# Scores of two heads at once in block two, and the query norm as the exponential's scale in block one

**Profile.** One profiled execution on the slowest core, in us unless ns is written; L12 is line 12 of the kernel. 1 busy time (PEld: TensorE's weight loads), 2 busy tenths in 40 slices (PEclk: granted clock), 3 DMA queues, 4 the chain that ended last, 5 costly groups with the idle time before them and its releaser, 6 DMA issues.

```text
span 1821.3 us, 24694 instructions
## 1 busy us (share of the span) xinstructions
PE 1788.1 (98%) x9943; PEld 1540.6 (85%) x9943; DVE 1105.9 (61%) x1316; ACT 813.5 (45%) x1135; POOL 157.3 (9%) x164
## 2 busy tenths in 40 slices
PE   7999999999999999999999999999999999999997
PEld 7999768888798788888888898888888888888886
DVE  4545755455566466567776556665665666666666
ACT  5334555544453544444444444344444444434443
POOL 0104465000000023000000000000000000000000
PEclk9999999999999999999999999999999999999998
DMA  9554433365486544565565556555555555555552
GB/s 323 186 174 139 139 116 130 125 207 187 139 256 190 156 139 139 162 185 182 188 185 186 186 184 208 190 194 189 189 184 184 186 194 186 193 186 184 185 186 91
DMA packets 253949, 324.67 MB, mean 178 GB/s; under 512 B 6048, under 2 KB 189984, under 8 KB 253344
## 3 DMA queue, kind: packets, MB, share of 16 engines
q1 hardware_dynamic: 251616, 320.31, 54.2%
q10 hardware_dynamic: 2256, 3.28, 0.5%
HBM read 321.47 MB, written 2.10 MB: 178 GB/s over the span
## 4 chain that ended last, share of the span: by engine, by line
issue 63%; PE 28%; POOL 5%; DMA 1%; ACT 1%; DVE 1%; SPq 0%; POOLq 0%; DVEq 0%
PE acc L528 4%; PE acc L488 4%; PE acc L490 4%; PE acc L489 4%; PE acc L529 2%; PE acc L516 2%; PE acc L517 2%; PE acc L515 2%; DMA raw<-w_in 1%; POOL ybuf L1983 1%; PE aux L650 1%; PE scores L616 1%; POOL tmp L1961 1%; POOL alibi L1974 1%; PE acc L502 0%
## 5 line engine op out<-in xcount | busy, mean ns | idle before, releaser
L1390 DVE TENSOR_TENSOR wlo<-raw,whi 128x1024 fp32r<-128x1024 f32 x591 | 736.0, 1246 | 590.0 <-ACT whi L1021 588.8
L1021 ACT ACTIVATE whi<-raw 128x1024 fp32r<-128x1024 f32 x591 | 625.5, 1060 | 763.8 <-PE acc L529 451.8
L528 PE MATMUL acc<-hboth,whi 128*128 128x512 f32 x2176 | 770.0, 399 | 0.0
L529 PE MATMUL acc<-hboth,wlo 128*128 128x256 f32 x2176 | 609.2, 280 | 0.0
L528 PEld LDWEIGHTS acc<-hboth,whi 128*128 128x128 f32 x2176 | 408.7, 188 | 101.9 <-issue 3.3
L529 PEld LDWEIGHTS acc<-hboth,wlo 128*128 128x128 f32 x2176 | 410.5, 189 | 0.4
L488 PE MATMUL acc<-whi,fhi 128*128 128x512 f32 x352 | 137.2, 390 | 0.0
L490 PE MATMUL acc<-whi,flo 128*128 128x512 f32 x352 | 137.1, 389 | 0.0
L489 PE MATMUL acc<-wlo,fhi 128*128 128x512 f32 x352 | 137.0, 389 | 0.0
L515 PE MATMUL acc<-xboth,whi 128*128 128x272 f32 x320 | 93.4, 292 | 6.3 <-DVE wlo L1390 6.3
L516 PE MATMUL acc<-xboth,whi 128*128 128x272 f32 x320 | 93.3, 292 | 0.0
(11 more groups left out here) (258 smaller groups left out, 2352.4 us busy)
## 6 DMA issues: line engine op xcount, KB each, us to landing
raw<-w_in SPq DMA_DIRECT2D x115, 1024.0 KB, 5.5
raw<-w_gate_up SPq DMA_DIRECT2D x88, 1024.0 KB, 5.0
raw<-w_down SPq DMA_DIRECT2D x44, 1024.0 KB, 5.1
raw<-w_out SPq DMA_DIRECT2D x32, 1024.0 KB, 5.1
raw<-w_branch_a SPq DMA_DIRECT2D x8, 1024.0 KB, 5.7
raw<-w_branch_b SPq DMA_DIRECT2D x8, 1024.0 KB, 5.7
xres<-x SPq DMA_DIRECT2D x1, 2048.0 KB, 16.4
bias<-rel_rows ACTq DMA_DIRECT2D x2, 1024.0 KB, 8.3
```

What stands on the lines that cost most here:

```text
L528: nc.tensor.matmul(o.rearrange("p (s t) -> p s t", t=TOK), hi, both[:, :, kt, 0:TOK], start=kt == 0, stop=False)
L529: done = nc.tensor.matmul(o[:, 0:TOK], lo, both[:, 0, kt, 0:TOK], start=False, stop=kt == tiles - 1)
L1021: nc.scalar.activation(whi[:, j % 4], raw[:, j // 2, 2 * (j % 2):2 * (j % 2) + 2, :], ACT.Copy).then_inc(hi_ready, 1)
L1390: nc.vector.tensor_tensor(wlo[:, j % 4], raw[:, j // 2, 2 * (j % 2):2 * (j % 2) + 2, :], whi[:, j % 4].bitcast(F32), ALU.subtract).then_in ...
```

**Old kernel.**

| what | before |
|---|---|
| median of 3 runs | 1819.62 us (1819.14 to 1824.45) |
| the profiled execution, its span | 1823.38 us, 1821.3 us |
| TensorE matmuls busy | 1788.1 us (98%) |
| VectorE, ScalarE, GpSimd busy | 1105.9, 813.5, 157.3 us |
| DMA queue of the weights, share of 16 engines | 54.2% |
| mean granted TensorE clock | 0.992 |
| 240 to 265 us (block one's "a" queries): TensorE busy, clock | 20.66 of 25.00 us, 0.95 |
| 597 to 720 us (block two's attention): TensorE busy, clock | 123.00 of 123.00 us, 1.00 |

**Computes.**

```python
def gqa_axial_mixer(qa, ka, va, q_g, k_g, ang_row, ang_col, pos):        # block one
    q = axial_rope(rmsnorm(heads_first(qa, A_HEADS, HEAD_DIM), q_g), ang_row, ang_col)
    k = axial_rope(rmsnorm(heads_first(ka, A_KV_HEADS, HEAD_DIM), k_g), ang_row, ang_col)
    ...
        s = jnp.einsum('bkgqd,bksd->bkgqs', qs[0], k).astype(jnp.float32) * scale   # 1/sqrt(128)
        p = jax.nn.softmax(s, axis=-1)

def chunked_rel_attention(q, k, v, rel_bias):                            # block two
    ...
    s = jnp.einsum('bnihd,bnjhd->bhnij', qc, kb).astype(jnp.float32) * scale
    ...
    s = s + bias[None, :, None]
    p = jax.nn.softmax(s, axis=-1).astype(v.dtype)
    o = jnp.einsum('bhnij,bnjhd->bnihd', p, vb)
```

**Modification.** Block two: for every second item TensorE issues the scores of two heads (the even head on rows 0 to 63, the odd one on rows 64 to 127), alternating between the halves; each head has one bank with both query tiles in it (128 and 256 keys), instead of one bank for each query tile. Nothing is issued at the odd items. Block one: the "a" queries are rotated without their norm factor. GpSimd computes the factor, with the 1/sqrt(128) in it, after both rotations of a half; VectorE multiplies the negated maximum by it, and ScalarE takes it as the scale of the exponential. The rotations wait for the eviction at their start and for the sums of squares only before the last instruction, and stand at piece 2 and 4 of the block instead of 3 and 4.

```diff
@@ -266,6 +266,16 @@
         sbank = [ctx.enter_context(nc.psum_tensor(f"scores{i}", [P, CW], F32)) for i in range(2)]
         aux = [ctx.enter_context(nc.psum_tensor(f"aux{i}", [P, CW], F32)) for i in range(2)]
 
+        def scores2(n, i):
+
+            return sbank[n % 2][:, 0:P] if i == 0 else sbank[n % 2][:, P:P + TOK]
+
+        def q_scale(n):
+
+            h = n - 16
+            r = 3 + 2 * (h // 4)
+            return rss[:, r:r + 2, h % 4]
+
         def pslot(n):
 
             if n < ITEMS1 and n % 3 == 2:
@@ -316,7 +326,7 @@
         rbc_ready = sem("rbc_ready")
         scores_ready, biased, negmax, exped, probs = sem("scores_ready"), sem("biased"), sem("negmax"), sem("exped"), sem("probs")
         pt_ready, osq, ovar, attended, y_scaled = sem("pt_ready"), sem("osq"), sem("ovar"), sem("attended"), sem("y_scaled")
-        alibi_ready, rope_squares, roped = sem("alibi_ready"), sem("rope_squares"), sem("roped")
+        alibi_ready, rope_squares, roped, q_rstd = sem("alibi_ready"), sem("rope_squares"), sem("roped"), sem("q_rstd")
         qk_taken = sem("qk_taken")
         silu_a, gated = sem("silu_a"), sem("gated")
 
@@ -595,6 +605,8 @@
                     pe.wait_ge(turned, TURNED[((2, 1), (6, "scaled"))[n // 8]])
                 if n in (ITEMS1, ITEMS1 + 8):
                     pe.wait_ge(turned, TURNED[Q_W2 + 2 + (n - ITEMS1) // 8, "scaled"])
+                if n > ITEMS1 and n % 2:
+                    return
                 if n:
 
                     pe.wait_ge(*((exped, n) if is_a(n - 1) else (biased, n if n <= 16 else n - 8)))
@@ -609,12 +621,15 @@
                         done = nc.tensor.matmul(sbank[i][:, 0:KEYS], qta[:, h, i * P:(i + 1) * P],
                                                 kta[:, h // 4, :], start=True, stop=True)
                 else:
-                    h = n - ITEMS1
-                    r = slice(64 * (h % 2), 64 * (h % 2) + 64)
+                    pair_of = (n - ITEMS1) // 2
                     for i in range(TT):
                         keys = P * (i + 1)
-                        done = nc.tensor.matmul(sbank[i][:, 0:keys], q2t[r, h // 2, i * P:(i + 1) * P],
-                                                k2t[r, h // 2, 0:keys], start=True, stop=True)
+                        for h in range(2):
+                            r = slice(64 * h, 64 * h + 64)
+                            done = nc.tensor.matmul(scores2(h, i), q2t[r, pair_of, i * P:(i + 1) * P],
+                                                    k2t[r, pair_of, 0:keys], start=True, stop=True)
+                            if (i, h) == (1, 0):
+                                done.then_inc(scores_ready, 1)
                 done.then_inc(scores_ready, 1)
 
             def transpose_probs(n):
@@ -1070,7 +1085,7 @@
                         keys = KEYS if n < ITEMS1 else P * (i + 1)
                         e = pslot(n)[:, i, 0:keys]
                         done = nc.scalar.activation(e, sbank[i][:, 0:KEYS] if is_a(n) else e, ACT.Exp,
-                                                    bias=sm[:, n, i:i + 1], scale=SCALE_A if is_a(n) else 1.0,
+                                                    bias=sm[:, n, i:i + 1], scale=q_scale(n)[:, i:i + 1] if is_a(n) else 1.0,
                                                     accum_out=sm[:, n, 2 + i:3 + i])
                     done.then_inc(exped, 1)
 
@@ -1432,14 +1447,19 @@
                         else:
                             keys = P * (i + 1)
                             bias = bias2[:, n - ITEMS1, TOK - keys:TOK]
-                        done = nc.vector.tensor_tensor_reduce(pslot(n)[:, i, 0:keys], sbank[i][:, 0:keys], bias, 1.0, -3e38,
+                        scored = sbank[i][:, 0:keys] if is_b(n) else scores2(n, i)
+                        done = nc.vector.tensor_tensor_reduce(pslot(n)[:, i, 0:keys], scored, bias, 1.0, -3e38,
                                                               ALU.add, ALU.max, mx[:, i:i + 1])
                         if i == 0:
                             s = chain.step(done)
                     done.then_inc(biased, 1)
                     chain.after(s)
                     dve.wait_ge(biased, n + 1 if is_b(n) else n - 7)
-                nc.vector.tensor_scalar(mx, mx, -SCALE_A if is_a(n) else -1.0, None, ALU.mult).then_inc(negmax, 1)
+                if is_a(n):
+                    dve.wait_ge(q_rstd, (n - 16) // 4 + 1)
+                    nc.vector.scalar_tensor_tensor(mx, mx, -1.0, q_scale(n), ALU.mult, ALU.mult).then_inc(negmax, 1)
+                else:
+                    nc.vector.tensor_scalar(mx, mx, -1.0, None, ALU.mult).then_inc(negmax, 1)
 
             rinv_step = {}
 
@@ -1935,16 +1955,29 @@
                 shape = v.shape[1]
                 return nc.gpsimd.tensor_tensor(v, v, half[0:v.shape[0], 0:shape], ALU.pow)
 
+            def query_factors(half_q):
+
+                r = 3 + 2 * half_q
+                pool.wait_ge(rope_squares, r + 2)
+                rs = rss[:, r:r + 2, :].rearrange("p r h -> p (r h)")
+                chain.after(chain.step(nc.gpsimd.tensor_scalar(rs, rs, HD * EPS, None, ALU.add)))
+                rsqrt(rs).then_inc(q_rstd, 1)
+
             def rotate(r, src, rows, heads, table):
 
-                pool.wait_ge(rope_squares, r + 1)
+                queries = r >= 3
+                if queries:
+                    pool.wait_ge(evicted, EVICTED[7 + (r - 3) // 2])
+                else:
+                    pool.wait_ge(rope_squares, r + 1)
                 if r == 0:
                     pool.wait_ge(rope_tables, 1)
                 if r:
                     pool.wait_ge(roped, r)
                 rs = rss[0:rows, r, 0:heads]
-                chain.after(chain.step(nc.gpsimd.tensor_scalar(rs, rs, 1.0 / HD, EPS, ALU.mult, ALU.add)))
-                chain.step(rsqrt(rs))
+                if not queries:
+                    chain.after(chain.step(nc.gpsimd.tensor_scalar(rs, rs, 1.0 / HD, EPS, ALU.mult, ALU.add)))
+                    chain.step(rsqrt(rs))
                 w = heads * HD
                 cos, sin = rope[0:rows, table[0], :], rope[0:rows, table[1], :]
                 t0, t1 = tmp[0:rows, 0, 0:w], tmp[0:rows, 1, 0:w]
@@ -1961,6 +1994,10 @@
                         s = chain.step(nc.gpsimd.tensor_tensor(dims(t1[:, at:at + 32], [HD, heads], [1, 32]), dims(src[:, other:other + 32], [HD, heads], [1, 32]),
                                                                dims(sin[:, at:at + 32], [0, heads], [1, 32]), ALU.mult))
                 chain.after(s)
+                if queries:
+                    pool.wait_ge(rope_squares, r + 1)
+                    nc.gpsimd.tensor_tensor(src, t0, t1, ALU.add).then_inc(roped, 1)
+                    return
                 chain.after(chain.step(nc.gpsimd.tensor_tensor(t0, t0, t1, ALU.add)))
                 nc.gpsimd.tensor_tensor(by_head(src), by_head(t0), dims(rs, [1, heads], [0, HD]), ALU.mult).then_inc(roped, 1)
 
@@ -1992,8 +2029,11 @@
                         rotate(j - 3, stg[:, j - 3, 0:256], P, 2, (4 + j - 3, 7 + j - 3))
                     if j == 5:
                         rotate(2, stgm[:, 0:256], META, 2, (6, 9))
-                if b and W1[b - 1][0] == "qa" and j in (3, 4):
-                    rotate(3 + 2 * (b - 8) + j - 3, stg[:, j - 3, :], P, 4, (j - 3, 2 + j - 3))
+                if b and W1[b - 1][0] == "qa" and j in (2, 4):
+                    i = j // 2 - 1
+                    rotate(3 + 2 * (b - 8) + i, stg[:, i, :], P, 4, (i, 2 + i))
+                if b and W1[b - 1][0] == "qa" and j == 5:
+                    query_factors(b - 8)
 
             pool.wait_ge(half_set, 1)
             for g in range(8 * Q_WOUT):
```

**Forecast.** The prediction took TensorE to bound the kernel almost everywhere. Block one's 7.1 us and block two's 6.2 us sum to 13.3 us, giving 1806.3 us, stated as 1806.5, range 1802.5 to 1814.

**After the run.** Change in run time: -0.8%.

The change takes 1806.03 us, median of 4 runs (1805.68 to 1806.15), against 1819.8 us before in the same comparison: a ratio of 0.992, 95% interval 0.9908 to 0.9932, or 13.8 us less. The profiled execution of after took 1806.06 us, its span 1804.0.

The account below looks back on a forecast made before the run.

Parts of the forecast that it names:

- Block one, said to give 7.1 us: Block one's query rotation: TensorE's wait for GpSimd and the slow stretch after it should go, 7.1 us.
- The clock's 3.0 us: Block one, after the wait: some 6 us run at 1.2 instead of 2.4 GHz, costing about 3.0 us more.
- The wait's 4.1 us: Block one: TensorE waits once, 4.1 us, for GpSimd's last rotated query tile; this should go.
- One detail: Block one: the granted clock was said to fall to 0.50 after TensorE's wait.
- The tile was said to come about 10 us earlier: Block one: last rotated tile, at 263.26 us before, estimated about 10 us earlier, 6 us before TensorE asks for it.
- The exponential's scale and the maximum's extra factor are off the path.: Block one: the exponential's scale and the maximum's extra factor were said to be off the path; no size given.
- Block two, said to give 6.2 us: Block two's scores: a pair of heads takes 0.93 us instead of 1.70; eight pairs give 6.2 us.
- The halves overlap: Block one's pair, on alternating halves, took 0.66 us against 0.92 on all rows, read as the halves overlapping.
- No new wait: Block two: TensorE still asks for VectorE's progress one piece behind, so no new wait was expected.
- The way to a slower time: Block two: TensorE reaches pairs before VectorE reads the odd head's bank; seven waits add 50 us, about 1856; slower, chance 0.04.
- the sum of 13.3 us: Whole kernel: block one's 7.1 us and block two's 6.2 us together, giving 1806.3 us.

Follow-up runs that it names:

- block two's part alone: The change with block one's norm factor, constant exponential scale and rotation places put back as before; 1811.69 us, ratio 0.995.
- block one's part alone: The change with block two's scores issued one head at a time again, as before; 1817.31 us, ratio 0.9979.

**Why the prediction was right, and which of its terms was off.**

The main cause of the measured 13.8 us: TensorE sets the time, and the change took two pieces off its path, the time of block two's scores (7.9 us) and a wait for GpSimd in block one with the half clock behind it (6.6 us). With block two's part alone the kernel took 1811.7 us against 1819.8, and from its first scores to the first branch sum 223.3 us instead of 231.2. With block one's part alone the stretch in which the queries are rotated, from the first scores of the "b" heads to the first of the "a" heads, took 123.2 us instead of 129.8. That kernel's time fell by less, to 1817.3 us, since most of its runs seem to have had a later stage, which the change doesn't touch, at the slower of two paces (last section); from block two's part alone to the whole change the time falls from 1811.7 to 1806.0 us, 5.7 us for block one's part. Both stretches stand again in the whole change: 7.9 + 6.6 = 14.5 us, less 0.5 us given back between the two.

**Block one, said to give 7.1 us: a wait of 4.1 us for GpSimd's last rotated tile and about 3.0 us at half the clock.** Measured 6.6, then 0.5 given back. The mechanism is the one named. The wait is gone, the granted clock is 1.00 from 264 to 270 us where it stood at 0.50 (1.2 GHz) and came back at the end, and with this part undone alone the 4.1 us and the 0.50 returned. The clock's 3.0 us were sized rightly: the same 694 matmuls of the stretch were busy for 121.6 us instead of 124.5, 2.9 less. The wait's 4.1 us were not all gained: TensorE's idle time in the stretch fell by 3.7 us, as its waits for VectorE at the scores grew by some 0.4. So a wait of 4.1 us cost some 2.9 us more than itself (2.4 with block two's part alone, where the stretch was busy for 124.05 us). One detail was read wrongly: the clock fell within the wait and not after it, as it was 0.62 on average from 262 to 264 us and TensorE resumed at 263.30. With the early places kept and the factor put back into the rotation, a wait of 1.1 us was left and the clock didn't fall. The tile was said to come about 10 us earlier and came 12 (251.19 us for 263.26), 7.9 before it is asked for.

**Not separated in the prediction: which part of block one's change does it.** Either does, but for 0.9 us. With the rotations put back behind the bias, but without the factor, there was no wait (1807.3 us); with the factor, but early, 1.1 us were left (1806.6). The fold into the exponential is thus worth at most 0.9 us if the first rotation starts in GpSimd's idle 5.87 us (the stretch took 124.1 us without the fold and 123.2 with it).

**"The exponential's scale and the maximum's extra factor are off the path."** Nearly. The exponential of a 272-wide tile takes 585 ns (median) with a scale for each row, and took 495 with a constant; the first "a" scores now wait 0.4 us for ScalarE and 0.4 for VectorE, where only 0.2 for VectorE stood before. The Trainium skill, "ScalarE: Activation LUTs", section "What ACT_TABLE_LOAD costs", says that each operand with one value for every partition adds about 93 ns to such an instruction; this trace agrees, with 90.

**Block two, said to give 6.2 us: the step that was mis-sized.** It gave 7.9. The prediction scaled a pair of block one by its columns of scores, at 0.66 us for 544, and came to 0.93 us for a pair; it took 0.86. And it priced only the columns: it left out what a group of half-row products costs at its start and end. With all four products of a pair on the same half the attention still took 2.8 us less than before, though no two halves worked at once (228.4 against 231.2 us): the price of eight groups saved, as far as is known, for the banks of the scores changed along with the groups and no run separates the two. The second half of the rows is worth the other 5.1 us (223.3 against 228.4), 1.50 us for a pair on one half and 0.85 on both. The Trainium skill, "TensorEngine Tiling (Array Packing)", section "Tiling Modes", Key Properties, says both things: tiles of the array load and multiply in parallel, and a change of the tiling mode, not of the tile, drains the engine. The trace agrees with the first by 0.85 against 1.50 us, and is consistent with the second by starts of 0.32 and 0.34 us at a group's edges, where 0.23 is usual; that the edge is a drain no run here shows.

**"The halves overlap" when they alternate.** They overlap, but not because they alternate: with the even head's products first and then the odd head's, a pair took 0.86 us all the same.

**"No new wait" at the pair's boundaries.** Right: no wait of block two's scores stands in the trace of after. The way to a slower time, 50 us of waits for VectorE, did not occur.

That the sum of 13.3 us came so close to 13.8 is in part luck, as two terms missed in opposite directions: 0.5 too much in block one (and 0.5 more given back), 1.7 too little in block two.

**What to carry to other kernels.**

Products with a contraction of 64 are worth gathering into one group that uses both halves of the rows: here that saved 0.65 us a pair by the overlap and 0.35 us for each group less (2.8 us by eight), in whichever order the group's products are issued. Where the engine that sets the time waits for another, look at its granted clock behind the wait: here 4.1 us of waiting made the work behind it 2.9 us longer. And before arithmetic is moved to another engine to shorten a queue, see whether the queue has an idle gap into which the same work fits: here the earlier place alone gave all but 0.9 us.

**What the runs showed that was not expected.**

The branch stage, which follows block two's attention, runs from its first to its last branch sum at one of two paces, with no wait and no lower clock in the profile to tell them apart. In the profiled runs of before and of block one alone it took 152.7 us; in all six profiled kernels with block two's scores in pairs 149.7 to 149.8. TensorE's 512-column matmuls of this stage took a median of 398 ns in before and 394 in after, at a granted clock of 1.00 in both, and TensorE was busy throughout:

```profile
L528 PE MATMUL acc<-aboth,whi x128: 395/398/403, 823.2 to 969.8; 128*128 128x512 f32 x128
```

```profile
L538 PE MATMUL acc<-aboth,whi x128: 392/394/396, 808.8 to 952.7; 128*128 128x512 f32 x128
```

The ten times of the kernel with block one's part alone fall into two groups 3 us apart (eight at 1817.0 to 1818.1, two at 1814.1), and those of before spread from 1818.5 to 1824.5 us, so both kernels seem to do both. The four runs of each of the six paired kernels ranged over 2 us at most, with the profiled one, at the quicker pace, among the longer ones, so that pace seems to be theirs throughout. Whether and how the pairs bring it about stays open: no run here changes anything in that stage. Before's median of 1819.8 us lies among its shorter times, so little of the 13.8 us can come from it. The attention's 7.9 us hold none of it: at the pooling products behind the last scores (first start at 736.6 us in before and 722.1 in after, less block two's first scores at 597.8 and 591.3) the lead of the pairs is already 8.0 us, and 2.9 us with all products on one half (728.3 less 592.4). The two paces are also why the difference can't be split more finely than about 3 us by medians alone, and why the terms above are taken from stretches of the traces.
